# Last sparse-attention units spread over the last projection group, compressed attention beside the first branch products

## The diff under test

The orders of the three engines in the mixer are rewritten. On TensorE, values(5) to values(7) and probs_t(7, ...) go between the parts of `win(10)`; block scores and block values go behind it, and among the branch products. The scores' banks of `DD` now take branch products 0, 1 and 2, and `GU` only product 3, since the compressed attention still lies in `GU`; the reads of the merges follow. On ScalarE and VectorE the copies, evictions, splits and softmax steps are put in the order that goes with it. Earlier in the mixer (left out of the listing) the same steps are moved by a few places: `win(7)` and `win(8)` against scores and transposes, and the compress products and hidden fills against units 0 to 4. No matmul is added or dropped. The diff, cut to the last part of the mixer:

```diff
@@ -415,8 +415,8 @@
-        MIX0 = ["tq0", "tk0", "tk2", "T00", "T10", "V0", "T20", "T30", "V2", "gtk", "T40", "W2", "V4", "T50", "T60", "T70", "pcT", "V6", "fa0", "fb0", "fm0", "fm2"]
-        MIX1 = ["tq1", "tk1", "tk3", "T01", "T11", "V1", "T21", "T31", "V3", "gtv", "T41", "VC", "T51", "T61", "V5", "T71", "V7", "fa1", "fb1", "fm1", "fm3"]
+        MIX0 = ["tq0", "tk0", "tk2", "T00", "T10", "V0", "T20", "T30", "V2", "gtk", "T40", "W2", "V4", "T50", "T60", "T70", "V6", "fa0", "pcT", "fb0", "fm0", "fm2"]
+        MIX1 = ["tq1", "tk1", "T01", "tk3", "T11", "V1", "T21", "T31", "V3", "gtv", "T41", "VC", "T51", "T61", "V5", "T71", "V7", "fa1", "fb1", "fm1", "fm3"]
@@ -1205,7 +1205,7 @@
     def branch(q, t):
         e, k0, ts = ent[seg["branch"] + q], 4 * (q // 2), slice(t * P, (t + 1) * P)
-        dst = (GU[:, t, :], DD[:, t, :], DD[:, 2 + t, :], GU[:, t, :])[q]
+        dst = (DD[:, t, :], DD[:, 2 + t, :], DD[:, t, :], GU[:, t, :])[q]
@@ -1234,111 +1234,111 @@
...
     pe.wait_ge(t_used[1], spot(base, "gtv"))
     values_of_blocks()
-    scores(7)
+    values(4)
+    win(9, "b1")
     probs_t(5, 0)
     probs_t(5, 1)
+    scores(7)
+    probs_t(6, 0)
+    probs_t(6, 1)
+    for t in range(TT):
+        pe.wait_ge(gu_used[t], n.gu)
+    win(10, "a0")
+    values(5)
+    probs_t(7, 0)
+    win(10, "a1")
+    win(10, "b0")
+    probs_t(7, 1)
+    values(6)
+    win(10, "b1")
+    values(7)
+    pe.wait_ge(ya_ready, 1)
+    fill(ya, 0)
+    fill(ya, 1)
     pe.wait_ge(t_used[0], spot(base, "W2"))
     for t in range(TT):
         pe.wait_ge(gu_used[t], n.gu)
     block_scores()
-    probs_t(6, 0)
-    probs_t(6, 1)
-    values(5)
-    probs_t(7, 0)
+    pe.wait_ge(t_used[0], spot(base, "fa0"))
+    pe.wait_ge(t_used[1], spot(base, "fa1"))
+    pe.wait_ge(exp_done, 7)
+    branch(0, 0)
+    branch(0, 1)
     block_probs_t()
     pe.wait_ge(t_used[0], spot(base, "pcT"))
     pe.wait_ge(t_used[1], spot(base, "VC"))
     pe.wait_ge(csc_used, 1)
     block_values()
-    probs_t(7, 1)
-    values(6)
-    values(7)
-    pe.wait_ge(oc_used, 1)
-    win(10, "a0")
-    pe.wait_ge(ya_ready, 1)
-    fill(ya, 0)
-    win(10, "a1")
-    fill(ya, 1)
-    win(10, "b0")
-    win(10, "b1")
+    pe.wait_ge(exp_done, 8)
+    branch(1, 0)
     pe.wait_ge(yb_ready, 1)
     fill(yb, 0)
     fill(yb, 1)
-    pe.wait_ge(t_used[0], spot(base, "fa0"))
-    pe.wait_ge(t_used[1], spot(base, "fa1"))
-    for t in range(TT):
-        pe.wait_ge(gu_used[t], n.gu)
-    branch(0, 0)
-    pe.wait_ge(exp_done, 7)
-    branch(1, 0)
-    branch(0, 1)
+    branch(1, 1)
     pe.wait_ge(t_used[0], spot(base, "fb0"))
     pe.wait_ge(t_used[1], spot(base, "fb1"))
-    pe.wait_ge(exp_done, 8)
+    pe.wait_ge(br_used[0], 2)
     branch(2, 0)
     branch(2, 1)
-    branch(1, 1)
-    pe.wait_ge(br_used[0], 2)
+    pe.wait_ge(oc_used, 1)
     branch(3, 0)
     pe.wait_ge(br_used[2], 2)
     fill(merged, 0)
@@ -1351,8 +1351,8 @@
     w_out(0, 0, 0)
     pe.wait_ge(br_used[3], 2)
     fill(merged, 2)
+    w_out(1, 0, 0).then_inc(used[ent[seg["w_out"] + 0].slot], 1)
     fill(merged, 3)
-    w_out(1, 0, 0).then_inc(used[ent[seg["w_out"] + 0].slot], 1)
     w_out(0, 0, 1)
     pe.wait_ge(t_used[0], spot(base, "fm2"))
     pe.wait_ge(t_used[1], spot(base, "fm3"))
@@ -1848,80 +1848,80 @@
...
     evac(9)
-    exps(6)
     probs(5, 0)
     probs(5, 1)
-    exps(7)
     probs(6, 0)
     probs(6, 1)
-    act.wait_ge(cmx_ready, 1)
-    nc.scalar.activation(csc, csc, ACT.Exp).then_inc(cexp_ready, 1)
+    exps(7)
     probs(7, 0)
-    act.wait_ge(t_ready[0], spot(base, "pcT"))
-    nc.scalar.activation(pcT, TB[0:120, 0, 0:S], ACT.Copy).then_inc(t_used[0], 1)
+    split_to(seg["branch"] + 1 + 1)
+    split_to(seg["branch"] + 2 + 1)
     probs(7, 1)
-    split_to(seg["branch"] + 1 + 1)
+    evac(10)
     act.wait_ge(used[ga.slot], ga.split_before + 1)
     high("fa0", 0, col2[:, R_HG:R_HG + 1])
     high("fa1", 2, col2[:, R_HG:R_HG + 1])
-    evac(10)
-    split_to(seg["branch"] + 2 + 1)
+    act.wait_ge(cmx_ready, 1)
+    nc.scalar.activation(csc, csc, ACT.Exp).then_inc(cexp_ready, 1)
+    merge_gate(0)
+    act.wait_ge(t_ready[0], spot(base, "pcT"))
+    nc.scalar.activation(pcT, TB[0:120, 0, 0:S], ACT.Copy).then_inc(t_used[0], 1)
+    split_to(seg["branch"] + 3 + 1)
+    split_to(seg["w_out"] + 0 + 1)
     act.wait_ge(used[gb.slot], gb.split_before + 1)
     high("fb0", 4, 1.0)
-    merge_gate(0)
     high("fb1", 6, 1.0)
-    split_to(seg["branch"] + 3 + 1)
-    split_to(seg["w_out"] + 0 + 1)
     merge_gate(1)
     split_to(seg["w_out"] + 1 + 1)
     branch_done(0)
     high("fm0", 0, 1.0)
     high("fm1", 2, 1.0)
     split_to(seg["w_out"] + 2 + 1)
+    split_to(seg["w_out"] + 3 + 1)
     branch_done(2)
     high("fm2", 4, 1.0)
     high("fm3", 6, 1.0)
@@ -2596,7 +2596,7 @@
-        src = (GU if nn == 0 else DD)[:, t, :]
+        src = DD[:, 2 * nn + t, :]
@@ -2607,7 +2607,7 @@
-        src = DD[:, 2 + t, :] if nn == 0 else GU[:, t, :]
+        src = DD[:, t, :] if nn == 0 else GU[:, t, :]
@@ -2624,82 +2624,82 @@
...
     maxima(7)
+    add_outputs(4)
+    outputs(5)
+    dve.wait_ge(gates_ready, 1)
+    nc.vector.tensor_tensor(ya, ya, P3(C_G, 512), ALU.mult).then_inc(ya_ready, 1)
+    split_to(seg["branch"] + 1 + 1)
+    add_outputs(5)
+    outputs(6)
+    evac(10)
+    outputs(7)
+    low("fa0", 0, col2[:, R_HG:R_HG + 1])
+    low("fa1", 2, col2[:, R_HG:R_HG + 1])
     block_softmax_1()
     block_softmax_2()
+    add_outputs(6)
     block_softmax_3()
-    add_outputs(4)
-    outputs(5)
-    add_outputs(5)
+    split_to(seg["branch"] + 2 + 1)
+    add_outputs(7)
     block_outputs()
-    outputs(6)
-    outputs(7)
-    add_outputs(6)
-    add_outputs(7)
     add_block_outputs()
     nc.vector.memset(wgt[:, 0:1], 0.0).then_inc(yb_ready, 1)
-    low("fa0", 0, col2[:, R_HG:R_HG + 1])
-    low("fa1", 2, col2[:, R_HG:R_HG + 1])
-    evac(10)
-    split_to(seg["branch"] + 1 + 1)
+    merge_a(0, 0)
+    merge_a(0, 1)
     low("fb0", 4, 1.0)
-    split_to(seg["branch"] + 2 + 1)
     low("fb1", 6, 1.0)
-    merge_a(0, 0)
     split_to(seg["branch"] + 3 + 1)
+    merge_a(1, 0)
+    merge_b(0, 0)
+    merge_a(1, 1)
+    merge_b(0, 1)
     split_to(seg["w_out"] + 0 + 1)
-    merge_b(0, 0)
-    merge_a(0, 1)
-    merge_b(0, 1)
-    merge_a(1, 0)
-    merge_a(1, 1)
-    merge_b(1, 0)
     low("fm0", 0, 1.0)
     low("fm1", 2, 1.0)
+    merge_b(1, 0)
     merge_b(1, 1)
     split_to(seg["w_out"] + 1 + 1)
     low("fm2", 4, 1.0)
```

More of the change, by code:

```diff
@@ L1236, in pe_mixers @@
                 win(7, "a1")
+                win(7, "b0")
                 q_fill(1)
-                win(7, "b0")
                 pe.wait_ge(kd_copied, 1)
                 kd_fill(0)
+                win(7, "b1")
                 kd_fill(1)
+                kd_fill(2)
                 ho_products()
-                kd_fill(2)
-                win(7, "b1")
                 pe.wait_ge(t_used[0], spot(base, "tq0"))
@@ L1249, in pe_mixers @@
                 scores(0)
-                kd_fill(3)
                 pe.wait_ge(ho_copied, 2)
@@ L1255, in pe_mixers @@
                 win(8, "a0")
+                win(8, "a1")
                 probs_t(0, 0)
+                probs_t(0, 1)
+                win(8, "b0")
+                probs_t(1, 0)
                 scores(2)
[L1258 to L1263, removed]
                 win(8, "b1")
-                values(1)
                 scores(3)
-                probs_t(2, 0)
-                probs_t(2, 1)
+                kd_fill(3)
                 for t in range(TT):
@@ L1271, in pe_mixers @@
                 compress(0, 0)
-                probs_t(3, 0)
+                values(0)
+                probs_t(1, 1)
                 compress(0, 1)
-                values(2)
+                probs_t(2, 0)
+                values(1)
                 pe.wait_ge(t_used[1], spot(base, "tk3"))
                 scores(4)
+                probs_t(2, 1)
+                probs_t(3, 0)
+                compress(1, 0)
+                compress(1, 1)
                 probs_t(3, 1)
[L1278 to L1282, removed]
+                values(2)
                 pe.wait_ge(gelu_ready, 2)
                 win(9, "a0")
-                hidden_fill(1)
-                scores(6)
+                hidden_fill(0)
+                scores(5)
                 probs_t(4, 0)
-                win(9, "a1")
+                values(3)
                 pe.wait_ge(t_used[0], spot(base, "gtk"))
                 keys_of_blocks()
+                win(9, "a1")
+                hidden_fill(1)
+                win(9, "b0")
                 probs_t(4, 1)
-                win(9, "b0")
-                win(9, "b1")
-                values(4)
+                scores(6)
                 pe.wait_ge(t_used[1], spot(base, "gtv"))
                 values_of_blocks()
-                scores(7)
+                values(4)
+                win(9, "b1")
                 probs_t(5, 0)
                 probs_t(5, 1)
+                scores(7)
```

(95 more changed lines are left out.)

## The program it belongs to

```python
def second_block(x, ...):
    xn = rmsnorm(h, norm1_g[l])
    proj = xn @ w_in[l]                       # the projection, in groups of columns
    a_q, a_f, a_i, a_g, b_q, b_kv, b_gate, m_gate = jnp.split(proj, SPLIT_POINTS, axis=-1)
    y_a = hgrn2_mixer(a_q, a_f, a_i, a_g, lb_all[l], hgrn_norm_g[l])
    y_b = nsa_mixer(b_q, kc, vc, ks_, vs_, kw_, vw_, b_gate, positions, ...)
    g_a, g_b = jnp.split(jax.nn.sigmoid(m_gate), 2, axis=-1)
    merged = g_a * (y_a @ w_br_a[l]) + g_b * (y_b @ w_br_b[l])     # the branch products
    h = h + merged @ w_out[l]

# nsa_mixer, for each query block
p_c = masked_softmax(qb . kc, cmp_end <= t)   # compressed attention over 15 blocks
o_c = p_c . vc
o_s = masked_softmax(qb . k_sel) . v_sel      # selected blocks: at 256 tokens, all of the causal ones
o_w = masked_softmax(qb . k_w) . v_w          # window
out = gate0 * o_c + gate1 * o_s + gate2 * o_w
```

## Baseline

| | before |
|---|---|
| time, median of 3 runs | 1425.05 us (1423.18 to 1428.24) |
| the profiled execution | 1430.18 us, span 1428.5 us |
| TensorE matmuls busy | 1387.6 us, 97% of the span |
| VectorE busy | 808.2 us, 57% |
| ScalarE busy | 681.7 us, 48% |
| mean granted TensorE clock | 0.992 of full speed |
| share of the last chain on TensorE | 91% |
| DMA, mean | 173 GB/s |

### Its profile

One profiled execution on the slowest core, in us unless ns is written; L12 is line 12 of the kernel. 1 busy time (PEld: TensorE's weight loads), 2 busy tenths in 40 slices (PEclk: granted clock), 3 DMA queues, 4 the chain that ended last, 5 costly groups with the idle time before them and its releaser, 6 DMA issues.

```text
span 1428.5 us, 17369 instructions
## 1 busy us (share of the span) xinstructions
PE 1387.6 (97%) x6524; PEld 1131.2 (79%) x6524; DVE 808.2 (57%) x886; ACT 681.7 (48%) x873; POOL 43.8 (3%) x100
## 2 busy tenths in 40 slices
PE   5999999999999999999999999999999999999997
PEld 4888878888888788888877788887787678888886
DVE  4545567664554665454568755456676456665553
ACT  5344355454444544434467543445663455454442
POOL 1000000010000100000011100000000000000000
PEclk9999999999999999999999999999999989999999
DMA  7655655546556454555742365665553243465540
GB/s 245 207 190 192 205 172 188 186 144 196 190 176 233 164 183 143 193 188 188 244 149 69 95 218 185 191 199 172 202 177 119 75 165 118 148 237 204 177 162 30
DMA packets 160156, 247.09 MB, mean 173 GB/s; under 512 B 9006, under 2 KB 104424, under 8 KB 160104
## 3 DMA queue, kind: packets, MB, share of 16 engines
q1 hardware_dynamic: 159824, 246.28, 51.9%
q10 hardware_dynamic: 280, 0.10, 0.0%
HBM read 245.30 MB, written 1.05 MB: 172 GB/s over the span
## 4 chain that ended last, share of the span: by engine, by line
PE 91%; ACT 3%; DVE 3%; issue 1%; DMA 0%; POOL 0%; ACTq 0%; POOLq 0%; DVEq 0%
PE GU L528 17%; PE GU L530 17%; PE GU L529 16%; PE DD L528 11%; PE DD L530 11%; PE DD L529 11%; PE TB L565 2%; PE TB L701 2%; DVE xl L1999 1%; ACT whi L1410 1%; PE GU L1158 1%; ACT xh L1422 1%; DVE wlo L1984 1%; PE DD L1128 0%; ACT junk L1431 0%
## 5 line engine op out<-in xcount | busy, mean ns | idle before, releaser
L1984 DVE TENSOR_TENSOR wlo<-raw,whi 128x2048 fp32r<-128x2048 f32 (+1 forms) x226 | 513.5, 2281 | 258.6 <-ACT whi L1410 258.5
L1410 ACT ACTIVATE whi<-raw 128x2048 fp32r<-128x2048 f32 (+1 forms) x226 | 430.3, 1910 | 178.5 <-PE DD L530 166.5
L528 PE MATMUL GU<-whi,xh 128*128 128x512 f32 (+1 forms) x1088 | 432.6, 398 | 13.4 <-DVE xl L1999 8.9
L530 PE MATMUL GU<-whi,xl 128*128 128x512 f32 (+1 forms) x1088 | 424.3, 390 | 0.0
L529 PE MATMUL GU<-wlo,xh 128*128 128x512 f32 (+1 forms) x1088 | 423.6, 389 | 0.0
L528 PEld LDWEIGHTS GU<-whi,xh 128*128 128x128 f32 x1088 | 205.5, 189 | 61.9 <-issue 15.8
L530 PEld LDWEIGHTS GU<-whi,xl 128*128 128x128 f32 x1088 | 205.3, 189 | 43.3
L529 PEld LDWEIGHTS GU<-wlo,xh 128*128 128x128 f32 x1088 | 205.7, 189 | 39.3
L528 PE MATMUL DD<-whi,hth 128*128 128x512 f32 x496 | 194.8, 393 | 0.0
L530 PE MATMUL DD<-whi,htl 128*128 128x512 f32 x496 | 193.2, 390 | 0.0
L529 PE MATMUL DD<-wlo,hth 128*128 128x512 f32 x496 | 193.0, 389 | 0.0
(11 more groups left out here) (270 smaller groups left out, 896.6 us busy)
## 6 DMA issues: line engine op xcount, KB each, us to landing
raw<-in_w_ffn_gate SPq DMA_DIRECT2D x88, 512.0 KB, 4.0
raw<-in_w_ffn_up SPq DMA_DIRECT2D x88, 512.0 KB, 4.9
raw<-in_w_ffn_down SPq DMA_DIRECT2D x88, 512.0 KB, 4.3
raw<-in_w_ff SPq DMA_DIRECT2D x64, 512.0 KB, 4.3
raw<-in_w_in SPq DMA_DIRECT2D x40, 512.0 KB, 4.5
raw<-in_w_conv_in SPq DMA_DIRECT2D x24, 512.0 KB, 4.8
raw<-in_w_kv SPq DMA_DIRECT2D x16, 512.0 KB, 4.8
raw<-in_w_conv_out SPq DMA_DIRECT2D x8, 512.0 KB, 4.8
```

The costliest lines, as they stand in the source:

```text
L528: pe.matmul(dst, h, w_h, start=start, stop=False)
L530: return pe.matmul(dst, l, w_h, start=False, stop=stop)
L1410: nc.scalar.activation(whi[s][:, 0:size], raw[s][:, 0:size], ACT.Copy).then_inc(hi_done[s], 1)
L1984: nc.vector.tensor_tensor(wlo[s][:, 0:size], raw[s][:, 0:size], whi[s][:, 0:size].bitcast(F32), ALU.subtract).then_inc(lo_done[s], 1)
```

## Forecast, written ahead of the run

TensorE was taken to set the time, so only its waits and low clock could be won: 1425 - 8.5 (clock) - 2.0 (waits) + 2.5 (given back) = 1417 us, range 1412 to 1426.

## Measured

New time over old: 0.9974, so close to no change.

| | before | after |
|---|---|---|
| median | 1425.39 us (1422.60 to 1429.41, 15 runs) | 1421.6 us (1420.54 to 1422.47, 15 runs) |
| ratio | | 0.9974, 95% interval 0.9965 to 0.9983 |
| mean time of the 15 runs | 1425.54 us | 1421.61 us |
| profiled execution | 1430.18 us, span 1428.5 us | 1420.54 us, span 1418.8 us |
| mean granted clock, profiled execution | 0.992 | 0.999 |

The new kernel is 3.8 us faster. The two profiled executions differ by 9.6 us. The spread of the times has shrunk too, from 6.8 us to 1.9 us.

A forecast was written before the change was run, and what follows sets the result against it.

The forecast's parts named there:

- 8.5 us of lost clock: Behind the mixer's run of small products, clock falls to 0.74 and 0.55; the change was to hold it, minus 8.5 us.
- The waits, 2.0 us: TensorE's three waits around the clock's fall, 0.79, 0.73 and 0.47 us, were all to go, minus 2.0 us.
- the copy of the compressed probabilities: Copy of pcT, exposed between its transpose and the block values, behind the merge gate's 1.92 us sigmoid; within 2.5 us.
- The 2.5 us given back: Sum allowed for the exposed copy of pcT, the addition to yb, and the split of fa0 and fa1: plus 2.5 us.
- the split of ya: fa0 and fa1 have only the block scores to hide their split under; part of the 2.5 us.
- the addition to yb: This 1.22 us step must end under branch(1, 0); part of the 2.5 us.
- The way to slower: values(7), fills, block scores and fa1 wait form a sparse run; branch products pay 8.5 us; about 1430 us; slower 0.11.

## Afterwards

### Why the prediction missed the size

I forecast 1417 us and a gain of 8 us; the kernel took 1421.6 us and gained 3.8 us. The direction was right, and so was the mechanism, a fall of the clock and waits that the new order takes away. One term of the sum was far too large.

**The main cause of the gain** is that TensorE's clock no longer falls in the last part of the mixer. In the profiled execution of the old kernel it stood at 0.74 and 0.55 of full speed in two windows of 12 us behind a run of small products; in the new kernel it is 1.00 there, and the mean clock is 0.999 in all 15 executions. By 45 more executions of the old kernel the fall cost 2.9 us on average, the larger part of the gain; waits shorter by 1.3 us are the other part. With the late units packed together again, the mean clock was 0.995 to 0.998 in all 10 executions and the kernel took 1424.4 us. A fall can be brought into the new kernel too: with 64 instructions of 30 columns added behind the block scores of the new kernel, the clock fell and the kernel took 1434.8 us, 13.2 us more, of which 6.8 us are the added work. With 8 dense matmuls added to the old kernel in its sparse run, it took 1423.4 us, and the old kernel beside it 1425.6 us: more work, less time.

**The step that failed: 8.5 us of lost clock, taken off the median.** I took 8.5 us off 1425 us. They were read from the profiled execution, which had run 1430.18 us, and the median stands for executions with a smaller loss. The old kernel's 45 further executions range from a mean clock of 0.999 at 1422.9 us to 0.992 at 1430.1 us. The fall costs them 1425.8 - 1422.9 = 2.9 us on average, and 2.4 and 3.3 us in the two largest groups (13 executions each, at 1425.3 and 1426.2 us). The same sum set against the profiled execution's own time, 1430.2 - 8.5 - 2.0 + 2.5 = 1422.2 us, would have been within a microsecond of the result. That time stood in the table, 5 us above the median, and the warning was there to read: an execution that is slower than the median may owe it to the very loss that one wants to remove.

The clock's share was also a little too large within that execution: windows give 8.5 us, and executions at 0.992 and at 0.999 differ by 7.2 us. Some 0.6 us of the low clock passes while TensorE waits; the rest of this difference is open.

**The waits, 2.0 us, were read rightly.** I had all three waits going, of 0.79, 0.73 and 0.47 us, and a new wait at the copy of the compressed probabilities. In the new kernel a wait of 0.47 us is left, at that copy.

**The 2.5 us given back were too many; 0.7 us were.** The copy of the compressed probabilities costs 0.47 us, not more, since the merge gate's sigmoid (1.92 us) ends at 1182.58 us, before the transposes are through; the split of ya costs 0.23 us (VectorE ends its last low part at 1177.26 us, and the first branch product starts at 1177.36; the profile names no releaser, so this reading goes by the times); the addition to yb is hidden. Counted right, waits fall by 2.0 - 0.7 = 1.3 us. With the clock's average of 2.9 us this makes 4.2 us, and the means of the runs differ by 1425.54 - 1421.61 = 3.9 us. The old kernel's executions at a mean clock of 0.999 (1422.9 us) stand 1.3 us above the new kernel's 1421.6 us, which is what the waits alone are worth.

**The way to slower did not come about, and its mechanism is real.** I had feared a new sparse run of the last unit's values, the transposes of ya and the block scores. From 1172.7 to 1177.4 us it stands there, and the clock holds. A further 6.8 us of small products behind it were enough to bring the clock down over the branch products.

**What brings the clock down.** In the old kernel's profile the clock falls behind a run of small products with a wait of 0.79 us in it. That wait is not needed for the fall. With it taken by 8 dense matmuls the mean clock was 0.998 or 0.999 in 10 of 10 executions; with the same wait taken by 30-column products it was 0.992 to 0.997 in 7 of 7, and in the profiled one the clock fell while TensorE was busy all the time. Two things stay open. Behind the dense matmuls the profiled execution still shows a short fall, 1.7 us of clock, behind waits of 0.73 and 0.47 us, so waits may add to it. And the small products added are plain fp32, the dense ones fp32r, so that their width alone does it is not shown. The Trainium skill, page "TensorE: Matmul & The Clock Gate", section "HAM oscillation — how this bites in real kernels", ties such falls to waits for data between bursts of matmuls. One run agrees, with a wait for VectorE: in the old kernel with its last two units spread over the last projection group, the clock of the window of 6 us behind a wait of 4.4 us was 0.72. The two runs with small products added are another case, in which a busy TensorE was slowed.

**Which half of the change did it.** With the units packed together again and the compressed attention left late, the clock fell again and the kernel took 1424.4 us, so the spreading is needed. Whether the spreading alone is enough stays open: the old kernel with only its last two units spread got 5.9 us of new waits and took 1435.4 us. Its trace shows only that the clock still falls at the old place, where the block scores and the values of unit 5 stand in one run. The changes in the earlier part of the mixer were not tried alone; the clock is 1.00 there in both kernels.

What also stays open is where the clock was low in the executions that were not profiled; their mean clock and time are known, not their windows. That the steps in time come from this one fall is inferred from the mean clock, and from the 0.999 of every execution of the new kernel.

### What to carry to other kernels

Before taking a loss that a trace shows off a median, set the profiled execution's own time and mean clock beside the median: if it is slower, the loss may be larger there than elsewhere, and the sum belongs to the profiled time. Where a kernel's times fall into steps that follow the clock, the gain of removing the fall is the average over the steps. On a kernel that TensorE bounds, it is worth trying to put small matmuls among wide ones rather than in a run of their own: in two runs here a run of them cost the clock of what followed though TensorE was busy all the time.
